# Attention scores divided by the head's slope, and four key turns moved between projections

**Profiler page.** One profiled execution on the slowest core, in us unless ns is written; L12 is line 12 of the kernel. 1 busy time (PEld: TensorE's weight loads), 2 busy tenths in 40 slices (PEclk: granted clock), 3 DMA queues, 4 the chain that ended last, 5 costly groups with the idle time before them and its releaser, 6 DMA issues.

```text
span 1426.6 us, 31846 instructions
## 1 busy us (share of the span) xinstructions
PE 1379.0 (97%) x14103; PEld 805.8 (56%) x14103; DVE 339.1 (24%) x762; ACT 155.2 (11%) x419; POOL 69.4 (5%) x121
## 2 busy tenths in 40 slices
PE   9999999999997999999998999999988999999997
PEld 7888788788875568335444335335433335335443
DVE  5122222324459653102110120011110120002111
ACT  3000000001122642000100000000100000000201
POOL 3000000001001531000000000000000000000000
PEclk9999999999997999999999999999999999999999
DMA  9977764465355795899999999999999999999995
GB/s 323 355 290 282 266 237 144 154 233 191 116 164 181 223 296 205 342 386 408 425 407 425 426 424 410 425 405 410 426 407 425 425 425 408 425 385 391 426 425 215
DMA packets 95121, 475.60 MB, mean 333 GB/s; under 512 B 9944, under 2 KB 35720, under 8 KB 70143
## 3 DMA queue, kind: packets, MB, share of 16 engines
q1 hardware_dynamic: 92855, 467.57, 83.0%
q0 software_dynamic: 2128, 5.99, 1.4%
HBM read 469.65 MB, written 12.71 MB: 338 GB/s over the span
## 4 chain that ended last, share of the span: by engine, by line
PE 85%; DMA 11%; DVE 3%; ACT 1%; SPq 0%; issue 0%; DVEq 0%; ACTq 0%
PE banks L1249 32%; PE banks L825 14%; PE banks L1315 14%; PE banks L843 7%; PE banks L915 5%; DMA ring<-in_w_moe_gate 4%; DMA ring<-in_w_moe_up 3%; DMA ring<-in_w_moe_down 2%; PE banks L1176 2%; PE banks L1363 2%; PE banks L806 1%; PE banks L1004 1%; PE banks L1019 1%; PE banks L1035 1%; PE banks L1094 1%; DMA ring<-in_w_pool 1%
## 5 line engine op out<-in xcount | busy, mean ns | idle before, releaser
L1249 PE MATMUL banks<-ring,arena 128*32 128x512 f32 (+1 forms) x5376 | 518.9, 539 | 4.3 <-DMA ring<-in_w_moe_gate 3.2
L1249 PEld LDWEIGHTS banks<-ring,arena 128*32 128x32 f32 x5376 | 182.3, 110 | 317.0 <-issue 307.1
L1315 PE MATMUL banks<-ring,arena 128*32 128x256 f32 x4704 | 261.9, 381 | 16.8 <-DMA ring<-in_w_moe_down 14.4
L1315 PEld LDWEIGHTS banks<-ring,arena 128*32 128x32 f32 x4704 | 150.4, 110 | 121.4 <-DMA ring<-in_w_moe_down 20.6
L825 PE MATMUL banks<-hT,ring 128*128 128x264 f32 x896 | 202.6, 387 | 0.0
L825 PEld LDWEIGHTS banks<-hT,ring 128*128 128x128 f32 x896 | 169.3, 190 | 36.9 <-issue 8.4
L2150 DVE TENSOR_TENSOR xT<-banks,xT 128x264 f32<-128x264 f32 x56 | 24.2, 433 | 455.1 <-PE banks L1363 455.1
L843 PE MATMUL banks<-arena,ring 128*128 128x264 f32 x448 | 101.4, 387 | 0.0
L843 PEld LDWEIGHTS banks<-arena,ring 128*128 128x128 f32 x448 | 84.6, 190 | 19.2 <-issue 5.0
L2164 DVE TENSOR_TENSOR arena<-arena,banks 128x512 f32<-128x512 f32 (+1 forms) x42 | 24.0, 598 | 245.8 <-PE banks L1249 245.8
L915 PE MATMUL banks<-hT,ring 128*128 128x264 f32 x256 | 58.1, 386 | 0.0
(11 more groups left out here) (336 smaller groups left out, 789.9 us busy)
## 6 DMA issues: line engine op xcount, KB each, us to landing
ring<-in_w_moe_gate SPq DMA_DIRECT2D x64, 1792.0 KB, 21.1
ring<-in_w_moe_up SPq DMA_DIRECT2D x64, 1792.0 KB, 19.9
ring<-in_w_moe_down SPq DMA_DIRECT2D x32, 2048.0 KB, 19.5
ring<-in_w_moe_down SPq DMA_DIRECT2D x32, 1536.0 KB, 21.9
arena<-in_cache_kv SPq DMA_DIRECT2D x64, 256.0 KB, 8.0
ring<-in_cache_kv SPq DMA_DIRECT2D x128, 128.0 KB, 2.2
ring<-in_w_ffn_gate SPq DMA_DIRECT2D x7, 2048.0 KB, 14.9
ring<-in_w_ffn_up SPq DMA_DIRECT2D x7, 2048.0 KB, 13.2
```

The lines of the kernel that those rows point to most:

```text
L1249: last = mm(banks[CT * q:CT * (q + 1), 2 * t + part, 0:PART_W[part]], xe[:, c, CT * t:CT * (t + 1)], cols.rearrange("p (j s e) -> p s j e" ...
L1315: last = mm(banks[CT * q:CT * (q + 1), 6 + place // 2, 256 * (place % 2):256 * (place % 2 + 1)], mh[:, t, at:at + CT], w[:, r, 256 * h:256 ...
```

**Timings so far.**

| what | before |
|---|---|
| time, median of 3 runs | 1429.48 us (1428.27 to 1432.72) |
| the profiled execution's span | 1426.6 us |
| TensorE busy | 1379.0 us (97%) |
| VectorE busy | 339.1 us (24%) |
| DMA, mean over the span | 333 GB/s |
| projection 16 on TensorE (L915) | 403.28 us, for 3.72 us |
| projection 17: its row transposes (L875), its matmuls (L915) | from 406.84 us, from 407.71 us |
| projection 19 on TensorE | 416.59 us, for 3.73 us |
| first key scores of the decode tokens (L974) | 431.05 us |
| scores of the second prompt pair (L1004) | 464.25 us |
| first matmul of the output projection (L1176) | 525.30 us |

**Computes.**

```python
s_s = jnp.einsum('bqkgd,bkqnsd->bkgqns', q, gk) * scale \
    - slopes[:, :, None, None, None] * dist
mask_s = (pos <= q_pos[:, None, None])[:, :, None]
p_s = masked_softmax(s_s, mask_s, (-2, -1))       # the same for s_c (compressed) and s_w (window)
...
def masked_softmax(s, mask, axes):
    s = jnp.where(mask, s, NEG)
    m = jnp.max(s, axis=axes, keepdims=True)
    p = jnp.where(mask, jnp.exp(s - m), 0.0)
    return p / jnp.maximum(jnp.sum(p, axis=axes, keepdims=True), 1e-30)
```

**Change tried.** Queries are scaled by `SCALE / slope`, so scores come in units of the slope; the distance is added without a multiplication, and sum and maximum are one VectorE operation, `tensor_tensor_reduce`. The exponent takes the slope as its scale (in the prompt the fused operation scales itself). The compressed scores get the slope back: in the prompt in ScalarE's copy, now two, in the decode branch in an operation that is already there. In `TURNS` the 20 turns of parts 0 to 4 stand between projections, at other places than before, and only part 5 stays in the chain behind them.

```diff
+HUGE = 3e38
...
-    out["dist_c"] = np.broadcast_to(mid - PAST, (P, NCMP_D))
+    out["dist_c"] = (mid - PAST)[None, :] * SLOPES[p % NH][:, None]
...
+    out["q_scale"] = SCALE / SLOPES[heads]
...
-                            pe.wait_ge(ps_in, 2 * pair - 1 + k2)
+                            pe.wait_ge(ps_max, 2 * (2 * pair - 1 + k2))
...
-            nc.scalar.copy(pc_turned, banks[:, 6, :]).then_inc(cr_sb, 1)
+            for a in range(2):
+                fn(pc_turned[:, TP * a:TP * (a + 1)], banks[:, 6, TP * a:TP * (a + 1)], ACT.Copy,
+                   scale=K("cmp_slope")[:, a:a + 1]).then_inc(cr_sb, 1)
...
-                        act.wait_ge(ps_max, n + 1)
                         for r in range(2):
-                            last = fn(PR[:, n % 8, r, 0:width], PR[:, n % 8, r, 0:width], ACT.Exp,
+                            act.wait_ge(ps_max, 2 * n + r + 1)
+                            last = fn(PR[:, n % 8, r, 0:width], PR[:, n % 8, r, 0:width], ACT.Exp, scale=-1.0,
...
-            TURNS = {2: 1, 3: 1, 4: 1, 5: 1, 8: 1, 9: 1, 10: 1, 11: 1, 12: 1, 14: 1, 15: 1, 16: 1, 17: 1, 18: 1, 19: 2}
+            TURNS = {2: 1, 3: 1, 4: 1, 5: 2, 6: 2, 8: 2, 9: 2, 10: 1, 11: 2, 12: 2, 16: 2, 17: 2}
...
-                step(stt(sc_s[:, 512 * hf:512 * (hf + 1)], K("dist_d")[:, 512 * hf:512 * (hf + 1)], slope,
-                         sc_rows, ALU.mult, ALU.add))
+                step(tt(sc_s[:, 512 * hf:512 * (hf + 1)], K("dist_d")[:, 512 * hf:512 * (hf + 1)], sc_rows, ALU.add))
...
-                step(tt(s3, s3, bc(sm16[:, 48 + 8 * hf:56 + 8 * hf], 2, SLC), ALU.add))
...
-                step(red(sm[:, 13 + hf:14 + hf], sc_s[:, 512 * hf:512 * (hf + 1) + hf], AX, ALU.max, negate=True))
+                step(V.tensor_tensor_reduce(
+                    out=s3, in0=s3, in1=bc(sm16[:, 48 + 8 * hf:56 + 8 * hf], 2, SLC), scale=1.0,
+                    scalar=sm[:, 13:14] if hf else sc_s[:, PAST:PAST + 1], op0=ALU.add, op1=ALU.max,
+                    accum_out=sm[:, 14:15] if hf else sm[:, 13:14]))
...
-                step(stt(sc_w[:, 0:WIN], K("dist_d")[:, PAST - WIN:], slope, sc_rows, ALU.mult, ALU.add))
-                step.settle()
-                step(V.memset(sc_w[:, 0:1], NEG))
-                step.settle()
-                red(sm[:, 2:3], sc_w, AX, ALU.max, negate=True).then_inc(dec_max, 1)
+                step(V.tensor_tensor_reduce(
+                    out=sc_w[:, 0:WIN], in0=sc_rows, in1=K("dist_d")[:, PAST - WIN:], scale=1.0,
+                    scalar=sc_w[:, WIN:WIN + 1], op0=ALU.add, op1=ALU.max, accum_out=sm[:, 15:16]))
+                step.settle()
+                ts(sm[:, 2:3], sm[:, 15:16], K("neg_slope"), None, ALU.mult).then_inc(dec_max, 1)
...
             for i in range(4):
-                turn_keys(4, i)
+                turn_keys(5, i)
             selected_scores(0)
-            for i in range(4):
-                turn_keys(5, i)
...
-                stt(PR[:, n % 8, :, 0:width], bc(K("dist_p")[:, TP - width:TP], 1, 2), float(SLOPES[hd]),
-                    banks[:, 4 + n % 2, :].rearrange("p (r t) -> p r t", r=2)[:, :, 0:width], ALU.mult, ALU.add
-                    ).then_inc(ps_in, 1)
-                dve.wait_ge(ps_in, n + 1)
-                red(pst[:, n % 8, NEG_MAX], PR[:, n % 8, :, 0:width], AX, ALU.max, negate=True).then_inc(ps_max, 1)
+                for r in range(2):
+                    V.tensor_tensor_reduce(
+                        out=PR[:, n % 8, r, 0:width], in0=banks[:, 4 + n % 2, TP * r:TP * r + width],
+                        in1=K("dist_p")[:, TP - width:TP], scale=-float(SLOPES[hd]), scalar=HUGE,
+                        op0=ALU.add, op1=ALU.min, accum_out=pst[:, n % 8, NEG_MAX, r:r + 1]).then_inc(ps_max, 1)
```

More of the change, by code:

```diff
@@ L89, in constants @@
     mid = np.arange(NCMP_D) * CMP + (CMP - 1) / 2
-    out["dist_c"] = np.broadcast_to(mid - PAST, (P, NCMP_D))
+    out["dist_c"] = (mid - PAST)[None, :] * SLOPES[p % NH][:, None]
     out["slope"] = SLOPES[p % NH][:, None]
+    out["neg_slope"] = -SLOPES[p % NH][:, None]
+    heads = (2 * (np.arange(8) // GQA) + p[:, None] // HD) * GQA + np.arange(8) % GQA
+    out["q_scale"] = SCALE / SLOPES[heads]
+    out["cmp_slope"] = SLOPES[(2 * np.arange(2) + p[:, None] // NCMP_P % 2) * GQA + p[:, None] // CMP]
     i, n = np.arange(2)[None, :, None, None], np.arange(NCMP_P)[None, None, None, :]
@@ L355, in build @@
             "dec_max", "dec_exp", "imp_in", "imp_ps", "gd_ps", "dec_sum", "dec_scaled", "cr_sb", "vd_ps"))
-        ps_ps, ps_in, ps_max, ps_exp, pinv, pw_ready, pt_ps, pt_act, pt_dve, pv_done, o_sb = (sem(n) for n in (
-            "ps_ps", "ps_in", "ps_max", "ps_exp", "pinv", "pw_ready", "pt_ps", "pt_act", "pt_dve", "pv_done", "o_sb"))
+        ps_ps, ps_max, ps_exp, pinv, pw_ready, pt_ps, pt_act, pt_dve, pv_done, o_sb = (sem(n) for n in (
+            "ps_ps", "ps_max", "ps_exp", "pinv", "pw_ready", "pt_ps", "pt_act", "pt_dve", "pv_done", "o_sb"))
         pdt_ps, pdt_sb, od_sb, wo_ps, wo_added = (sem(n) for n in ("pdt_ps", "pdt_sb", "od_sb", "wo_ps", "wo_added"))
@@ L946, in prompt_compressed_rows @@
             def prompt_compressed_rows():
-                pe.wait_ge(cr_sb, 1)
+                pe.wait_ge(cr_sb, 2)
                 for n in range(4):
@@ L1487, in _ @@
             act.wait_ge(dec_max, 2)
-            fn(sc_s, sc_s, ACT.Exp, bias=sm[:, 1:2], accum_out=sm[:, 4:5]).then_inc(dec_exp, 1)
+            fn(sc_s, sc_s, ACT.Exp, bias=sm[:, 1:2], scale=K("slope"), accum_out=sm[:, 4:5]).then_inc(dec_exp, 1)
             act.wait_ge(pdt_ps, 1)
@@ L1491, in _ @@
             act.wait_ge(dec_max, 3)
-            fn(sc_w, sc_w, ACT.Exp, bias=sm[:, 2:3], accum_out=sm[:, 5:6]).then_inc(dec_exp, 1)
+            fn(sc_w, sc_w, ACT.Exp, bias=sm[:, 2:3], scale=K("slope"), accum_out=sm[:, 5:6]).then_inc(dec_exp, 1)
             for p in range(18):
@@ L1784, in _ @@
                 elif n < 20:
-                    stt(qT[:, (n - 12) // GQA, (n - 12) % GQA], banks[:, n % 4, 0:T], SCALE, rstd[:, :], ALU.mult, ALU.mult
+                    stt(qT[:, (n - 12) // GQA, (n - 12) % GQA], banks[:, n % 4, 0:T], K("q_scale")[:, n - 12:n - 11],
+                        rstd[:, :], ALU.mult, ALU.mult
                         ).then_inc(proj_dve, 1)
@@ L1850, in decode_compressed @@
                         ALU.mult))
-                step(stt(sc_c, K("dist_c"), slope, banks[:, 3, 32:32 + NCMP_D], ALU.mult, ALU.add))
+                step(stt(sc_c, banks[:, 3, 32:32 + NCMP_D], slope, K("dist_c"), ALU.mult, ALU.add))
                 step.settle()
@@ L1902, in selected_scores, with drop_and_max @@
                 score_rows(hf)
-                step(stt(sc_s[:, 512 * hf:512 * (hf + 1)], K("dist_d")[:, 512 * hf:512 * (hf + 1)], slope,
-                         sc_rows, ALU.mult, ALU.add))
+                step(tt(sc_s[:, 512 * hf:512 * (hf + 1)], K("dist_d")[:, 512 * hf:512 * (hf + 1)], sc_rows, ALU.add))
                 step.settle()
-            def drop_block(hf):
+            def drop_and_max(hf):
                 s3 = sc_s[:, 512 * hf:512 * (hf + 1)].rearrange("p (j t) -> p j t", t=SLC)
-                step(tt(s3, s3, bc(sm16[:, 48 + 8 * hf:56 + 8 * hf], 2, SLC), ALU.add))
+                step(V.tensor_tensor_reduce(
+                    out=s3, in0=s3, in1=bc(sm16[:, 48 + 8 * hf:56 + 8 * hf], 2, SLC), scale=1.0,
+                    scalar=sm[:, 13:14] if hf else sc_s[:, PAST:PAST + 1], op0=ALU.add, op1=ALU.max,
+                    accum_out=sm[:, 14:15] if hf else sm[:, 13:14]))
                 step.settle()
-            def selected_max(hf):
-                step(red(sm[:, 13 + hf:14 + hf], sc_s[:, 512 * hf:512 * (hf + 1) + hf], AX, ALU.max, negate=True))
-                step.settle()
+                if hf:
+                    ts(sm[:, 1:2], sm[:, 14:15], K("neg_slope"), None, ALU.mult).then_inc(dec_max, 1)
             def selected_sum():
@@ L1927, in window_max @@
             def window_max():
+                step(V.memset(K("dist_d")[:, PAST - WIN:PAST - WIN + 1], NEG))
                 score_rows(2)
-                step(stt(sc_w[:, 0:WIN], K("dist_d")[:, PAST - WIN:], slope, sc_rows, ALU.mult, ALU.add))
+                step(V.tensor_tensor_reduce(
+                    out=sc_w[:, 0:WIN], in0=sc_rows, in1=K("dist_d")[:, PAST - WIN:], scale=1.0,
+                    scalar=sc_w[:, WIN:WIN + 1], op0=ALU.add, op1=ALU.max, accum_out=sm[:, 15:16]))
                 step.settle()
-                step(V.memset(sc_w[:, 0:1], NEG))
-                step.settle()
-                red(sm[:, 2:3], sc_w, AX, ALU.max, negate=True).then_inc(dec_max, 1)
+                ts(sm[:, 2:3], sm[:, 15:16], K("neg_slope"), None, ALU.mult).then_inc(dec_max, 1)
             def window_sum():
@@ L1956, in _ @@
             decode_choice()
[L1957 to L1961, removed]
+            drop_and_max(0)
+            drop_and_max(1)
             compressed_weights()
```

**Predicted.** TensorE's projections were taken to bound until about 427 us, then a VectorE chain to 459.27 us, then TensorE's pairs. Gains of 7.7 us against 9.3 us lost made it 1.6 us slower: 1431 us, range 1424 to 1437.

**Effect.** Slower: a run takes 0.56% more time than it did.

The changed kernel takes 1438.96 us (median of 4 runs, 1438.2 to 1439.6) beside 1429.35 us of the kernel before in the same comparison (1428.27 to 1432.72): ratio 1.0056, 95% interval 1.0041 to 1.0072. It is slower by over 0.3%, and 1.96 us above the upper end of the forecast range. The kernel before was measured again beside the experiments; its median was 1431.96 us beside the first four and 1432.86 us beside the last two, its single executions lay between 1427.2 and 1434.8 us, and each ratio is taken to the executions of its own comparison.

The account below looks back on a forecast made before the run.

Parts of the forecast that it names:

- the late chain's gain: VectorE chain from 428.75 to 459.27 us, TensorE waiting: 4.6 us from key turns, about 1.4 from fused passes, 0.69 from window's maximum.
- The turns wait for their keys: Queries' projections: VectorE waits until 407 us for the fourth key part, delaying projections 16 and 17; 9.3 us lost.
- The late chain and the last pair: VectorE's late chain and the last prompt pair: fewer turns and passes, with perhaps 1 us at the pair, gain 7.7 us.
- Halving VectorE's passes in the pairs: Prompt pairs behind the late chain: TensorE sets their time, so fewer VectorE passes pay only at the last, perhaps 1 us.
- The sum is 1.6 us slower: Whole kernel: 9.3 us lost in projections against 7.7 us gained; the expert stage, loading as TensorE frees slots, passes it on.
- Strongest way to a slower end: At TensorE's new gap its clock falls, and the last key part lands behind its earlier turn: 1437 us; slower overall 0.20.

**Why the prediction was wrong.**

**The main cause: the moved turns delay SyncE's loads as well, and the late chain's gain doesn't reach SyncE.** The turn of key part 3 stands where the part hasn't landed; VectorE waits 12.2 us for it, the queries' projections end 9.3 us later, and SyncE, which waits for them before it loads the last key part, comes out of that wait 9.3 us later too. From there to the output weights it is one chain of work, some 80 us long, that doesn't follow VectorE. The output weights were issued from 508.28 us instead of 498.04, landed 5.5 us after TensorE was done with the pairs, and behind the pause TensorE's granted clock was lower (0.74 from 532 to 543 us), for another 2.6 us. Less the 0.64 us that TensorE waited there before, for VectorE, that is 7.5 of the 9.73 us by which the experts start later; the other 2.2 us are what the projections lost less what the attention gained. With SyncE's reading of page numbers put before its wait, and the gap in the projections left as it was, the kernel took 1432.05 us, 1.0008 of the kernel before, instead of 1438.96 us, 1.0056.

Point by point:

- *The turns wait for their keys, and projections 16 and 17 start at 409.9 and 416.2 us.* Right: 409.93 and 416.06. With the turns at places behind the landing of their part the gap was gone, and the kernel took 1430.45 us.
- *The late chain and the last pair give 7.7 us back.* Nearly right. From its first operation to the scores behind it the chain took 30.5 us before and 24.1 after, so 6.4 of the 6.7 us counted for it. At the last pair TensorE's wait for ScalarE's copy fell from 2.45 to 1.14 us, 1.3 us where 1 was counted, but a new wait of 1.20 us for a late value load, one of SyncE's, came up in the pairs. They ended 2.2 us later than before; the sum had said 1.6.
- *Halving VectorE's passes in the pairs pays only at the last one.* It nearly held: VectorE's busy time from 459 to 525 us fell from 44.9 to 33.2 us, but two pairs took 7.36 us where they took 7.48. The fused operations alone, turns where they were, gave 1428.05 us, ratio 0.9976.
- *The sum is 1.6 us slower, and the expert stage passes it on.* This step failed. The sum set the 9.3 us lost against the gain of the late chain along TensorE and VectorE only, and SyncE's queue was read for the keys alone. So the delay of SyncE's loads stood in the sum as nothing; it cost 7.5 us. The queue's rows behind the keys were there to be read: before the change the last load of the output weights was issued at 500.1 us, and none of them took more than 21.7 us to land, so that all had landed by 521.8 us, 3.5 us ahead of their use at 525.30. A chain with 3.5 us to spare was delayed by 9.3 us at SyncE's wait and by 10.2 us at the issue of the output weights. The expert stage did pass on what it got: its first matmul came 9.73 us later, the time rose by 9.6.
- *Strongest way to a slower end: the clock falls over the new gap, and the last key part lands late.* Half of it came, and at hardly any cost: the clock fell (0.60 from 410 to 416 us), and projection 16 took 6.24 us instead of 3.72, but VectorE began to read projection 13, whose bank projection 17 needs, only at 415.52 us, so that projection 17 could not have started much before its 416.06. The last key part made nobody wait. The clock fall that cost time came at the other gap, at the output weights.

The Trainium skill says under "DMA: Bandwidth & Descriptors", in the section "Anatomy of one DMA — SWDGE (gpsimd) path", that a DMA engine waits on no semaphore; the issuing sequencer does, ahead of the dispatch. This trace agrees for SyncE, in that all loads behind the window keys moved when SyncE's wait grew from 13.0 to 22.2 us.

The gain of the late chain was real and hidden twice: with the turns where their keys had landed the pairs ended 7.0 us earlier than before, but the time could not be told from that of the kernel before (1430.45 us, ratio 0.9995), because TensorE then waited 5.74 us for the output weights and ran on a lowered clock behind that. With half of the page numbers read ahead as well it took 1423.39 us, ratio 0.994. The page numbers moved in the kernel before gave 1430.02 us, ratio 0.9993, so that the 0.6% isn't the page numbers' own and belongs to the change with both obstacles removed.

What stays open: the moved turns without the fused operations took 1437.21 us, ratio 1.0042, but there TensorE itself was late (pairs done at 532.72 us, the clock at 0.50 from 460 to 470 us), and the output weights were not last. There the main cause above isn't what ends the wait; with the fused operations it is. By their times the two halves of the change don't add: 0.9976 for the fused operations and 1.0042 for the turns would make 1.0018 together, an estimate, and the whole change took 1.0056. How much of TensorE's lateness with the turns alone is the clock's was not tried.

**What to carry to other kernels.**

Before work is moved forward, compare its new time with the landing of its data, and when a gap is the price, follow the gap along every engine that waits behind it, the one that issues DMAs too: a gain on one chain can't be set against a loss that runs on along another. Look for the load that is used next after the stretch one shortens, and for how much earlier than its use it lands; here some 3 us of such slack bounded what 7 us off the attention could bring.

**What the runs showed that was not expected.**

- The issue of loads was the limit, not the bytes: 64 loads of 128 KB took SyncE 73.96 us, 1.16 us each, while the DMA engines were 0.38 to 0.40 busy at 112 to 119 GB/s (350 to 390 us). The Trainium skill says under "DMA: Bandwidth & Descriptors", section "Issuing engines are not separate DMA queues", that the time to initiate a DMA is usually small beside the DMA itself; for loads of this size, each with a page number read ahead of it, the measurement differs: 1.16 us of SyncE's time a load, beside 2.1 us from issue to landing (median).
- The output weights, 4 MB, took 22 us from their last issue to landing. From 510 to 530 us the DMA engines of the kernel after were fully busy at 211 GB/s; from 530 to 550 us, with expert weights alone but for the first 2 us, at 410 GB/s. Why the rate was half was not tried.
- The fused sum and maximum is two records on VectorE: 421 ns for 128x256 and 752 ns for 128x512 of f32, and a read of the accumulator of 83 ns, which starts as the pass ends.
